# Dilated attention woven between its projections, last output weights rounded late, and dummy products at two expert fronts

## The chip, the cores and the metric

The kernel runs on one core of one Trainium2 chip. The metric is the device time of one execution in microseconds (us), the median of several. The engines are TensorE (PE, with its weight loads PEld), VectorE (DVE), ScalarE (ACT), GpSimd (POOL) and SyncE (SP), which issues most of the transfers.

## The reference

256 tokens of width 1024 go through two blocks, all in float32. The first has two layers, each with a token mixer and a mixture of experts, modulated by an adaLN vector; the mixers are an RWKV-7 layer and the dilated attention. The second block has four layers, each a mixer (sparse attention NSA, stick-breaking `sb`, a convolution, block attention `moba`) and an MLP. What the change touches, cut down:

```python
# dilated attention: three groups (window, dilation), 8 heads of 128
qkv = einsum('bsd,de->bse', h, w_qkv)            # 1024 -> 3 groups x (q, k, v) x 1024
for gi, (window, dil) in enumerate(((128, 1), (512, 4), (2048, 16))):
    # |t - s| <= window / 2 in steps of dil, ALiBi bias, softmax, and its log denominator
    o, lse = dilated_group(q[gi], k[gi], v[gi], slopes[gi], window, dil)
alpha = softmax(stack(lses), axis=0)             # groups merged by their denominators
out = sum(alpha * outs) @ w_o
# hierarchical experts: top-1 of 4 groups, top-2 of the 8 experts in it
g_logits = x @ router_g + router_g_b
e_logits = x @ router_e + router_e_b
out = sum over the 32 experts of gate * (silu(x @ w_gate) * (x @ w_up)) @ w_down
```

## The kernel before

**Products.** Every large product is emulated: weights and activations are split into a rounded part and a remainder (`wh` and `wl`, `hh` and `hl`), and three products per slice of 128 replace one (lines 862 to 864 when features come out on the partitions, 883 to 885 for tokens). Weights come as 1 MB tiles in a fixed order (`ORDER`) through `ring`, which SP fills (line 626). For a tile `q`, `prep(q)` on ScalarE rounds the tile (`wh<-ring`, line 1592), and `prep(q)` on VectorE makes the remainder (`wl<-ring,wh`, line 2189). `PREP = 2`: there are two buffers, so ScalarE can round the tile after next only when TensorE has done the present one. With some tiles an adaLN block (`ada_blocks`, 2.35 us on VectorE in the rows) is added, from which the modulations `ada4` and `ada5` are later summed by 32 products on TensorE (line 940).

**Programs.** Each engine has its own program written in order by hand, along one list of stages, `order`; waits are on semaphores. Nothing is reordered at run time: what stands behind a waiting instruction on its engine waits too. PSUM has banks in groups: "lo" (4 banks, projection tiles and scores), "flip" and "out" (2 each) and "hi" (4).

**The dilated attention.** `dilA` and `dilB` are 18 projection tiles each, for four heads: of the three groups' q, k and v, two tiles each (two heads in a tile). Behind `dilA` come `ada4` and `att_dilA`, then `dilB`, `ada5`, `att_dilB` and the output projection `dilo` of four tiles. An attention phase has 8 units, one for each head and half of the queries. A unit is a score of six products (S, line 1437) into two "lo" banks; masks on VectorE (`masked`: two additions of the bias, which POOL makes, and a maximum, lines 2195 and 2763); an exponential on ScalarE (`exps`); a scaling on VectorE (`scaled`, line 2192); six transposes (flip, F, line 1445), evicted by ScalarE (`flips`); and twelve output products (O, line 1454). ScalarE rounds a head's output into `hh` (`out`), and VectorE makes its remainder `hl` (`low_part`). Heads of the first half are kept in `hf` and turned into `hh` and `hl` at the start of `att_dilB`. In a phase TensorE runs two scores ahead:

```python
                for u in range(n):
                    if u + ahead < n:
                        scores(u + ahead)
                    flip(u)
                    if u:
                        outs(u - 1)
```

**sb and moba.** These have their attention units already between their 12 projection tiles: `SB_BEHIND` and `MOBA_BEHIND` list which S, F and O stand behind which tile. In moba, Q and K are normalized and rotated on VectorE (`normed`, `turned`, lines 2195 and 2189) when a tile is evicted; in its loop VectorE does `prep`, then the masks of the new scores, then `normed` and `turned`, then `scaled`. With the last tile, `prep` of the output projection's second tile is already issued.

**The experts' front.** A mixture (`moe0`, `moe1`) begins with a norm, then a router on TensorE: a bias product (line 1290), 32 products (line 1296), 16 transposes (line 1303), and a ranking (lines 1308 to 1312); VectorE makes from it a permutation, with which TensorE gathers the tokens (line 1316). Toward the end of the front the permutation is transposed (line 1395). At the norms before an MLP a helper already exists which issues products whose results nobody reads, `ones` by `mats`, 128x256 in fp32:

```python
            def kept_busy(count):
                for i in range(count):
                    mm(ps[:, 4 + i % 4, 0:S], ones, mats[:, 0:S], start=True, stop=True, skip_group_check=True)
```

The functions which the change touches, and what calls them:

Of the kernel before, what the change touches and what calls it, by code (L numbers as in the profile page):

```python
# [83 lines left out]
MOBA_BEHIND = {3: "S0", 4: "S1 F0", 5: "S2 F1", 6: "S3", 7: "O0 F2 S4", 8: "O1 F3 S5", 10: "O2 F4 S6 O3 F5 S7", 11: "O4 F6 O5 F7 O6 O7"}  # L84
# [50 lines left out]
def arrange(I):  # L135
# [31 lines left out]
    for half in range(2):  # L167
        for gi in range(3):
            for part in range(3):
                for pr in range(2):  # L170
                    dil.append(up(qkv[:, gi, part, 2 * half + pr]))
    conv = g["conv_w_in_2"][0].reshape(D, 2, 4, 256)
# [209 lines left out]
for _h in "AB":  # L382
    _plan(f"dil{_h}", 18)
    _plan("ada4" if _h == "A" else "ada5", 1)
    _plan(f"att_dil{_h}", 8 * 2, flip=8 * 2, out=4)
# [81 lines left out]
def build(nc, d, out_d):  # L467
    ctx = ExitStack()
    with ctx:
# [145 lines left out]
        order = ["norm_tm0", "ada0", "mix", "rwkv", "rwo", "moe0", "norm_tm1", "dilA", "ada4", "att_dilA", "dilB", "ada5", "att_dilB", "dilo", "moe1",  # L615
# [138 lines left out]
        def lin_of(name):  # L754

            out = []
            for j, (q, m) in enumerate(zip(range(Q0[name], Q0[name] + dict(ORDER)[name]), LIN[name])):
                j = SB_TILES[j] if name in ("sb", "moba") else j
# [19 lines left out]
        QKV_DONE = {"dilA": 1, "dilB": 2, "nsa": 3}  # L778
        ROTATED = {p: 1 + max(i for i, (ch, _) in enumerate(PAIRS["moba"]) if ch // 2 % 4 == p) for p in range(4)}
        HEAD0 = {"dilA": 0, "dilB": 4, "nsa": 0, "sb": 0, "moba": 0}  # L780
        NEXT = {"dilB": "dilo", "nsa": "nsao", "sb": "sbo", "moba": "mobao"}

# [55 lines left out]
        def _(pe):  # L838
# [83 lines left out]
            def kept_busy(count):  # L922

                for i in range(count):
                    mm(ps[:, 4 + i % 4, 0:S], ones, mats[:, 0:S], start=True, stop=True, skip_group_check=True)
# [360 lines left out]
            def experts(i):  # L1286
# [4 lines left out]
                   start=True, stop=False, skip_group_check=True)  # L1291
                for pr in range(4):
# [25 lines left out]

                pe.wait_ge(ev("m_P"), i + 1)
# [70 lines left out]
                for a in range(3):  # L1390
                    t = claim("y", y0 + 3 + a)
# [38 lines left out]
            def attention(name):  # L1430
                n, w_ = UNITS_OF[name], wide_of(name)

                def scores(u):
                    for i, parts in enumerate(scores_of(name, u)):
                        t = claim("lo", SCORE[name, u] if (name, u) in SCORE else LO["att_" + name] + w_ * u + i)
# [21 lines left out]
                if name in ("sb", "moba"):  # L1457
                    return scores, flip, outs
# [12 lines left out]
            def woven(name):  # L1471
                for (what, i), m in zip(WOVEN[name], range(LO[name], LO[name] + len(WOVEN[name]))):
# [5 lines left out]
                    elif what == "gate":  # L1478
                        nsa_gate()
                    else:  # L1480
                        nsa_compress()

# [79 lines left out]
            steps = {"ada0": lambda: ada("ada0"), "ada4": lambda: ada("ada4"), "ada5": lambda: ada("ada5"), "mix": mix, "rwkv": rwkv, "nsa": lambda: (woven("nsa"), nsa_compress_values()),  # L1562
# [4 lines left out]
            for name in order:  # L1567
# [6 lines left out]
                else:  # L1574
                    linears(name, "dil" if name in ("dilA", "dilB") else None)
# [3 lines left out]
        def _(act):  # L1579
# [334 lines left out]
            def linears(name):  # L1914
                for j, q, m, kind in lin_of(name):
                    ready(act, "lo", m)
                    if name in ("dilA", "dilB"):
                        g, part, pr = j // 6, j % 6 // 2, j % 2
                        dst = VV[:, 2 * g + pr] if part == 2 else QK[:, 8 * g + 4 * part + 2 * pr:8 * g + 4 * part + 2 * pr + 2]
                    else:  # L1920
                        dst = VV[:, j - 8] if j >= 8 else QK[:, 2 * j:2 * j + 2]
                    copy(dst, tile("lo", m).rearrange("p (a b) -> p a b", a=2)).then_inc(free("lo", m), 1)
                    prep(q + PREP)
                if name in ("dilA", "dilB"):
                    K(copy(MxDn[:, 79:80], col("c")))
                    act.sem_inc(ev("qkv_done"), 1)

            def attention(name):
# [35 lines left out]
                def out(u):  # L1964
# [5 lines left out]
                    if name == "dilA":  # L1970
                        copy(hf[:, h, :], tile("out", m)[:, 0:S]).then_inc(free("out", m), 1)
# [5 lines left out]
                if name == "moba":  # L1977
                    return exps, flips, out
                if name != "dilA":
# [1159 lines left out]
```

## Time and profile before

| What | us |
|---|---|
| median of 3 runs | 2961.51 |
| lowest and highest | 2958.55 and 2972.33 |
| the profiled execution | 2964.74 |
| its span | 2963.0 |
| TensorE busy in it | 2794.4 (94%) |
| VectorE busy | 2072.7 (70%) |
| ScalarE busy | 1625.3 (55%) |
| POOL busy | 159.1 (5%) |

A time in the rows counts from the start of the span; a row with x12 stands for twelve instructions that follow each other, with the time from the first one's start to the last one's end, and a number in brackets is the engine's idle time before it with what ended it.

### The profile page before, as it was taken

To read this page: it belongs to the slowest core of one execution; us is meant where nothing else is said; L and a number is where in the kernel's file an instruction comes from. 1 tells how busy PE (TensorE), PEld (TensorE's weight loads), DVE (VectorE), ACT (ScalarE), POOL (GpSimd) and SP (SyncE) were. 2 spreads that over 40 slices of the span, in tenths; PEclk is the share of its full clock that TensorE was granted. 3 is DMA by queue.
4 is the path that set the end of the run, shared out by engine and by line. 5 is a ranking of instruction groups with operands and counts; after the bars stand their busy time and mean duration, and the time that the engine had idled before them with its cause. 6 is when DMAs were issued, how large, how long until landed. Compare 5 with 4: busy or idle time off the path is not lost.

```text
span 2963.0 us, 54249 instructions
## 1 busy us (share of the span) xinstructions
PE 2794.4 (94%) x22705; PEld 2539.9 (86%) x22705; DVE 2072.7 (70%) x2586; ACT 1625.3 (55%) x2317; POOL 159.1 (5%) x164
## 2 busy tenths in 40 slices
PE   6889998999998999899999999999999989999999
PEld 5877777778877999878787889999999879998999
DVE  7768875899995556589998665556555785558554
ACT  2445543688884344378888454446444724445443
POOL 0024430000000020100000000000000000000000
PEclk8979998899998999899999999999999999999999
DMA  8501124599995736179998413553455404543453
GB/s 320 229 2 46 60 74 153 207 358 354 353 359 186 266 130 245 43 281 352 353 357 332 184 59 129 183 185 143 151 180 182 154 16 174 182 159 139 147 181 127
DMA packets 78262, 572.77 MB, mean 193 GB/s; under 512 B 8802, under 2 KB 8930, under 8 KB 9186
## 3 DMA queue, kind: packets, MB, share of 16 engines
q1 hardware_dynamic: 76752, 558.93, 50.8%
q10 hardware_dynamic: 1298, 10.83, 0.9%
q8 instruction: 156, 2.56, 0.3%
q14 instruction: 56, 0.46, 0.0%
HBM read 568.67 MB, written 1.05 MB: 192 GB/s over the span
## 4 chain that ended last, share of the span: by engine, by line
PE 83%; DVE 12%; ACT 3%; DMA 1%; issue 1%; DVEq 0%; SPq 0%; ACTq 0%; PEldq 0%
PE ps L1339 14%; PE ps L1263 12%; PE ps L862 9%; PE ps L864 9%; PE ps L863 9%; PE ps L1360 7%; DVE arena L2195 4%; DVE wl L2189 2%; DVE arena L2189 2%; PE ps L1454 1%; PE ps L885 1%; PE ps L883 1%; PE ps L884 1%; PE ps L989 1%; PE ps L1437 1%; DVE hl L2189 1%
## 5 line engine op out<-in xcount | busy, mean ns | idle before, releaser
L2189 DVE TENSOR_TENSOR wl<-ring,wh 128x1024 fp32r<-128x1024 f32 (+1 forms) x560 | 937.7, 1695 | 469.7 <-ACT wh L1592 463.6
L1592 ACT ACTIVATE wh<-ring 128x1024 fp32r<-128x1024 f32 (+1 forms) x560 | 788.5, 1431 | 500.7 <-PE ps L864 296.1
L862 PE MATMUL ps<-hh,wh 128*128 128x256 f32 x2208 | 638.2, 289 | 47.2 <-DVE hl L2189 40.1
L863 PE MATMUL ps<-hh,wl 128*128 128x256 f32 x2208 | 631.4, 286 | 0.0
L864 PE MATMUL ps<-hl,wh 128*128 128x256 f32 x2208 | 631.2, 286 | 0.0
L862 PEld LDWEIGHTS ps<-hh,wh 128*128 128x128 f32 x2208 | 430.8, 195 | 56.3 <-issue 37.6
L863 PEld LDWEIGHTS ps<-hh,wl 128*128 128x128 f32 x2208 | 431.1, 195 | 1.5 <-issue 1.4
L864 PEld LDWEIGHTS ps<-hl,wh 128*128 128x128 f32 x2208 | 430.6, 195 | 0.0
L1263 PE MATMUL ps<-hidh,wh 128*128 128x256 f32 x1024 | 289.8, 283 | 0.0
L1263 PE MATMUL ps<-hidh,wl 128*128 128x256 f32 x1024 | 289.8, 283 | 0.0
L1263 PE MATMUL ps<-hidl,wh 128*128 128x256 f32 x1024 | 289.8, 283 | 0.0
L1589 ACT ACTIVATE arena<-arena 128x256 f32<-128x256 f32 (+7 forms) x420 | 206.0, 495 | 64.7 <-DVE arena L2763 15.5
L1592 ACT ACTIVATE arena<-ps 128x512 f32<-128x512 f32 (+3 forms) x158 | 86.9, 550 | 273.5 <-PE ps L864 175.3
L1339 PE MATMUL ps<-wh,parts 128*128 128x512 f32 x656 | 225.6, 405 | 1.2 <-DVE parts L2189 1.2
L1339 PE MATMUL ps<-hh,parts 128*128 128x512 f32 x624 | 211.5, 400 | 0.0
L1263 PEld LDWEIGHTS ps<-hidl,wh 128*128 128x128 f32 x1024 | 196.6, 192 | 0.0
L1263 PEld LDWEIGHTS ps<-hidh,wl 128*128 128x128 f32 x1024 | 196.6, 192 | 0.0
L1263 PEld LDWEIGHTS ps<-hidh,wh 128*128 128x128 f32 x1024 | 196.6, 192 | 0.0
L2189 DVE TENSOR_TENSOR hl<-ring,hh 128x1024 fp32r<-128x1024 f32 x160 | 189.6, 1219 | 3.9 <-ACT hh L1592 3.4
L1592 ACT ACTIVATE hh<-ring 128x1024 fp32r<-128x1024 f32 x160 | 168.3, 1061 | 35.0 <-PE ps L1339 30.9
L2195 DVE SCALAR_TENSOR_TENSOR arena<-ps,arena 128x512 f32<-128x512 f32 (+4 forms) x134 | 81.2, 619 | 110.9 <-PE ps L864 83.2
L1339 PEld LDWEIGHTS ps<-wh,parts 128*128 128x128 f32 x656 | 123.3, 188 | 28.4 <-issue 2.0
(275 smaller groups left out, 4951.5 us busy)
## 6 DMA issues: line engine op xcount, KB each, us to landing
ring<-in_stream SPq DMA_DIRECT2D x532, 1024.0 KB, 4.9
arena<-in_wcmp ACTq DMA_DIRECT2D x2, 2048.0 KB, 10.3
arena<-in_lora ACTq DMA_DIRECT2D x1, 2048.0 KB, 9.8
arena<-in_atm ACTq DMA_DIRECT2D x1, 1762.0 KB, 10.0
x<-in_xT ACTq DMA_DIRECT2D x1, 1024.0 KB
out<-x SPq DMA_DIRECT2D x1, 1024.0 KB, 3.9
arena<-in_rwm ACTq DMA_DIRECT2D x1, 736.0 KB, 12.8
cols<-in_cols ACTq DMA_DIRECT2D x1, 715.0 KB
```

Of the source, the lines that this page charges most:

```text
L862: mm(out, w[0], h[0], start=first, stop=False)
L863: mm(out, w[1], h[0], start=False, stop=False)
L864: return mm(out, w[0], h[1], start=False, stop=last)
L883: mm(o, a[0], W[0][:, k, :], start=k == 0, stop=False)
L884: mm(o, a[1], W[0][:, k, :], start=False, stop=False)
L1263: last = mm(o, W[a][:, f, c * P:(c + 1) * P], H[b][:, f, :], start=False, stop=False, skip_group_check=True)
L1339: last = mm(t, h[a][:, k, :], w[c][:, k, :], start=part == 0 and k == 0 and n == 0, stop=part == 1 and k == 3 and n == 2)
L1360: last = mm(t[n], h[a][:, f, :], w[c][:, f, 512 * n:512 * n + 512], start=e % INNER == 0 and f == 0 and j == 0, stop=e % INNER == INNER - ...
L1589: return nc.scalar.activation(out, in_, f, scale=scale, bias=bias, **k)
L1592: return nc.scalar.activation(out, in_, ACT.Copy)
L2189: return v.tensor_tensor(out, a, b, op)
L2195: return v.scalar_tensor_tensor(out, a, s, b, o1, o2)
```

## The change

The dilated projections are ordered by pairs of heads: for each pair the q and k tiles of all three groups, then the v tiles. The 16 units are put behind single tiles (`DIL_BEHIND`: S, F, O, half A or B, unit) in one stage `dil`, in which each engine has one loop over the 36 tiles; the products of `ada4` stand behind tile 17, those of `ada5` before the last flip. VectorE does for each tile the scaling of the units scored behind the tile before, `prep`, the masks of the newly scored units, and the adaLN block. The rounded heads of the first six are kept in `hf` until the end.

In `dil`, `sb` and `moba`, `prep` of the output projection's second tile is issued behind the units, no longer at the last tile. In moba the units move by about one tile, and VectorE normalizes and turns before the masks. At the experts' fronts `kept_busy` is called three times: 8 products behind the router's bias product, 9 before the wait for the permutation, and 7 before the last transposes.

```diff
+DIL_TILES = [6 * g + 2 * part + pr for pr in range(2) for parts in ((0, 1), (2,)) for g in range(3) for part in parts]
+DIL_BEHIND = {7: "SA0", 8: "FA0", 9: "OA0 SA1", 10: "FA1", 11: "OA1 SA2", 12: "FA2", 13: "OA2 SA3", 14: "FA3", 15: "OA3 SA4", 16: "FA4", 17: "SA5",
+              18: "OA4 FA5", 19: "OA5 SA6", 20: "FA6", 21: "OA6 SA7", 22: "FA7", 23: "OA7", 24: "SB0", 25: "FB0", 26: "SB1", 27: "OB0 FB1",
+              28: "OB1 SB2", 29: "FB2", 30: "OB2 SB3", 31: "FB3", 32: "OB3", 33: "SB4", 34: "FB4 SB5", 35: "FB5 SB6 OB4 SB7 OB5 FB6 OB6 FB7 OB7"}
-MOBA_BEHIND = {3: "S0", 4: "S1 F0", 5: "S2 F1", 6: "S3", 7: "O0 F2 S4", 8: "O1 F3 S5", 10: "O2 F4 S6 O3 F5 S7", 11: "O4 F6 O5 F7 O6 O7"}
+MOBA_BEHIND = {4: "S0", 5: "F0 S1", 6: "F1 S2", 7: "O0 F2 S3", 8: "O1 F3 S4", 9: "S5", 10: "O2 F4 O3 F5 S6 S7", 11: "O4 F6 O5 F7 O6 O7"}
...
-        order = ["norm_tm0", "ada0", "mix", "rwkv", "rwo", "moe0", "norm_tm1", "dilA", "ada4", "att_dilA", "dilB", "ada5", "att_dilB", "dilo", "moe1",
+        order = ["norm_tm0", "ada0", "mix", "rwkv", "rwo", "moe0", "norm_tm1", "dil", "dilo", "moe1",
...
+                kept_busy(8)
...
+                kept_busy(9, claim("lo", LO[f"gather{i}"]))
                 pe.wait_ge(ev("m_P"), i + 1)
...
+                    if a == 2:
+                        kept_busy(7, claim("up", JOBS * i + 1))
```

The loop `dilated` on TensorE:

```diff
+            def dilated():
...
+                for i, (name, j, q, m, kind) in enumerate(lins):
+                    linear(q, m, kind, parts_of="dil" if i == 0 else None)
+                    for what, of, u in DIL_BEHIND[i]:
+                        scores, flip, outs = heads[of]
+                        if what == "S":
+                            evicted(of, 14 + u // 4)
+                            scores(u)
+                        elif what == "F":
+                            if (of, u) == ("dilB", 7):
+                                ada("ada5")
+                            flip(u)
+                        else:
+                            evicted(of, 16 + u // 4)
+                            outs(u)
+                    if i == 17:
+                        ada("ada4")
```

On ScalarE:

```diff
+            def dilated():
...
+                    copy(dst, tile("lo", m).rearrange("p (a b) -> p a b", a=2)).then_inc(free("lo", m), 1)
+                    if i < 35:
+                        prep(q + PREP)
+                    else:
+                        for n in range(3):
+                            copy(hh[:, 2 * n:2 * n + 2, :], hf[:, 2 * n:2 * n + 2, :]).then_inc(hh_ready, 1)
+                    for what, of, u in DIL_BEHIND[i]:
+                        exps, flips, out = heads[of]
+                        {"S": exps, "F": flips, "O": out}[what](u)
+                prep(Q0["dilo"] + 1)
```

On VectorE:

```diff
+            def dilated():
...
+                    if i == 35:
+                        break
+                    for of, u in scored:
+                        heads[of][1](u)
+                    prep(q + PREP)
+                    for of, u in new:
...
+                        heads[of][0](u)
+                    scored = new
+                    if i == 18:
+                        modulation("ada4")
+                    if i < 34:
+                        ada_blocks(ADA_BEHIND[q + PREP])
+                masked, scaled, low_part = heads["dilB"]
+                scaled(5)
+                masked(6)
+                masked(7)
+                scaled(6)
+                scaled(7)
+                for n in range(3):
+                    dve.wait_ge(hh_ready, 4 * VER["dilo"] + n + 1)
+                    tt(hl[:, 2 * n:2 * n + 2, :], hf[:, 2 * n:2 * n + 2, :], hh[:, 2 * n:2 * n + 2, :].bitcast(F32), SUB).then_inc(h_ready, 1)
+                low_part(5)
+                prep(Q0["dilo"] + 1)
+                modulation("ada5")
+                low_part(7)
```

The loop of sb, alike on ScalarE and VectorE, and then that of moba on VectorE:

```diff
-                    prep(q + PREP)
+                    if i < 11:
+                        prep(q + PREP)
...
+                prep(Q0["sbo"] + 1)
...
-                        prep(Q0[name] + j + PREP)
-                        for u in scored:
-                            masked(u)
+                        if j < 11:
+                            prep(Q0[name] + j + PREP)
                         if j - 1 in tiles:
                             normed(tiles.index(j - 1))
                             turned(tiles.index(j - 1))
+                        for u in scored:
+                            masked(u)
                         for u in scored:
                             scaled(u)
...
+                    prep(Q0["mobao"] + 1)
```

## Rows read from the trace of the kernel before

**Rows 1.** The chain that ended last, shares of the span by engine (page, part 4)

```profile
PE 83%; DVE 12%; ACT 3%; DMA 1%; issue 1%; DVEq 0%; SPq 0%; ACTq 0%; PEldq 0%
```

**Rows 2.** Windows: length; busy PE, PEld, DVE, ACT, POOL; PEclk; DMA share; GB/s

```profile
1028.86:1065.61 36.75, 33.88 (x227) 30.92 (x225) 24.88 (x42) 19.49 (x38) 22.08 (x24) 0.91 0.17 60
1065.61:1169.37 103.76, 103.76 (x868) 103.76 (x866) 55.99 (x25) 41.23 (x36) 0.00 (x0) 1.00 0.66 243
1169.37:1207.66 38.29, 32.52 (x226) 29.50 (x225) 26.98 (x49) 21.03 (x41) 16.55 (x18) 0.96 0.17 57
2672.40:2747.62 75.22, 65.38 (x486) 59.69 (x485) 59.50 (x97) 44.90 (x82) 0.00 (x0) 1.00 0.36 127
508.90:529.30 20.40, 15.81 (x66) 15.05 (x67) 12.80 (x44) 4.88 (x7) 0.00 (x0) 0.50 0.00 0
2089.40:2092.60 3.20, 3.20 (x14) 2.93 (x13) 0.85 (x2) 0.77 (x2) 0.00 (x0) 0.50 0.89 328
```

**Rows 3.** Timeline of a projection tile: start, us, engine line op [idle before <-releaser]

```profile
1088.73 0.28 PE L883 MATMUL ps<-wh,hh 128*128 128x256 f32 x1
...
1089.42 1.90 ACT L1592 ACTIVATE wh<-ring 128x2048 fp32r<-128x2048 f32 x1
...
1091.36 2.29 DVE L2189 TENSOR_TENSOR wl<-ring,wh 128x2048 fp32r<-128x2048 f32 x1 [3.47 <-ACT wh L1592]
...
1093.56 2.35 DVE L2195 SCALAR_TENSOR_TENSOR arena<-ring,small,arena 128x2048 f32<-128x2048 f32 x1
```

**Rows 4.** Timeline of units in the first attention phase

```profile
1047.40 0.82 PE L1445 MATMUL ps<-mats,arena 128*128 128x128 f32 x6
...
1048.06 1.50 PE L1454 MATMUL ps<-arena 128*128 128x128 f32 x12
...
1049.40 1.46 PE L1437 MATMUL ps<-arena 128*128 128x256 f32 x6
...
1057.15 1.02 DVE L2195 SCALAR_TENSOR_TENSOR arena<-ps,arena 128x512 f32<-128x512 f32 x2 [0.27 <-PE ps L1437]
...
1059.32 0.94 ACT L1589 ACTIVATE arena<-arena 128x768 f32<-128x768 f32 x1 [0.23 <-DVE arena L2763]
...
1060.58 0.72 DVE L2192 TENSOR_SCALAR arena<-arena 128x768 f32<-128x768 f32 x1
```

**Rows 5.** Timeline, the modulation's products (ada5)

```profile
1169.37 3.63 PE L940 MATMUL ps<-mats,arena 128*128 128x1 f32 x32
```

**Rows 6.** Timeline of VectorE in moba, normalizing and turning a pair

```profile
2687.61 0.74 DVE L2195 SCALAR_TENSOR_TENSOR arena<-arena,cols 128x512 f32<-128x512 f32 x1
...
2688.50 2.82 DVE L2189 TENSOR_TENSOR arena<-arena 128x512 f32<-128x512 f32 x4
```

**Rows 7.** Timeline of the last outputs in sb and in moba

```profile
2086.23 2.29 DVE L2189 TENSOR_TENSOR wl<-ring,wh 128x2048 fp32r<-128x2048 f32 x1 [4.05 <-ACT wh L1592]
...
2089.00 2.60 PE L1454 MATMUL ps<-arena 128*128 128x256 f32 x8 [3.27 <-DVE hl L2189]
...
2746.32 1.55 PE L1454 MATMUL ps<-arena 128*128 128x256 f32 x8 [3.56 <-DVE hl L2189]
```

**Rows 8.** Timeline of TensorE at the experts' fronts (moe0; the last row moe1)

```profile
504.67 1.02 PE L905 MATMUL ps<-arena,mats 128*128 128x256 f32 x4
...
510.23 7.05 PE L1296 MATMUL ps<-cols,arena 128*128 128x36 f32 x32 [2.21 <-DVE arena L2192]
...
525.92 0.79 PE L1316 MATMUL ps<-parts,hh 128*128 128x512 f32 x1 [3.26 <-DVE parts L2192]
...
551.35 0.69 PE L1395 MATMUL ps<-mats,parts 128*128 128x128 f32 x2 [1.99 <-ACT parts L1592]
...
1277.36 0.69 PE L1395 MATMUL ps<-mats,parts 128*128 128x128 f32 x2 [0.55 <-ACT parts L1592]
```

**Rows 9.** Timeline of a norm, before and after POOL starts (917.80)

```profile
916.09 0.88 DVE L2195 SCALAR_TENSOR_TENSOR arena<-x,small,arena 128x256 f32<-128x256 f32 x2 [2.91 <-ACT arena L1589]
...
917.54 1.01 DVE L2195 SCALAR_TENSOR_TENSOR arena<-x,small,arena 128x256 f32<-128x256 f32 x2
```

More of the change, by code:

```diff
@@ L171, in arrange @@
                     dil.append(up(qkv[:, gi, part, 2 * half + pr]))
+    dil = [dil[18 * half + j] for half in range(2) for j in DIL_TILES]
     conv = g["conv_w_in_2"][0].reshape(D, 2, 4, 256)
@@ L381, with _plan_dil @@
 _plan("norm_tm1", 1)
[L382 to L385, printed above, removed]
+def _plan_dil():
+    _plan("dilA", 0)
+    _plan("dilB", 0)
+    LIN["dilA"], LIN["dilB"] = [], []
+    for i in range(36):
+        LIN["dilA" if i < 18 else "dilB"].append(_c["lo"])
+        _c["lo"] += 1
+        for what, name, u in DIL_BEHIND[i]:
+            if what == "S":
+                SCORE[name, u] = _c["lo"]
+                _c["lo"] += 2
+        if i == 17:
+            _plan("ada4", 1)
+        if i == 35:
+            _plan("ada5", 1)
+    for name in ("dilA", "dilB"):
+        _plan("att_" + name, 0, flip=8 * 2, out=4)
+_plan_dil()
 _plan("dilo", 4)
@@ L1481, in woven, with evicted @@
                         nsa_compress()
+            def dilated():
+                heads = {name: attention(name) for name in ("dilA", "dilB")}
+                lins = dil_tiles()
+                tile_of = {(name, j): m for name, j, q, m, kind in lins}
+                def evicted(name, j):
+                    m = tile_of[name, j]
+                    pe.wait_ge(free("lo", m), m // 4 + 1)
+                for i, (name, j, q, m, kind) in enumerate(lins):
+                    linear(q, m, kind, parts_of="dil" if i == 0 else None)
+                    for what, of, u in DIL_BEHIND[i]:
+                        scores, flip, outs = heads[of]
+                        if what == "S":
+                            evicted(of, 14 + u // 4)
[7 more added lines that the diff above has]
+                            outs(u)
+                    if i == 17:
+                        ada("ada4")
             def block_attention():
@@ L1969, in out @@
                     act.wait_ge(ev(name + "_out"), u + 1)
-                    if name == "dilA":
-                        copy(hf[:, h, :], tile("out", m)[:, 0:S]).then_inc(free("out", m), 1)
+                    if name == "dilA" or (name == "dilB" and u < 4):
+                        K(copy(hf[:, HEAD0[name] + h, :], tile("out", m)[:, 0:S]))
+                        act.sem_inc(free("out", m), 1)
                     else:
@@ L2738, in accumulate @@
                 gathered_in(name)
-            def only_prep(name):
-                for j in range(dict(ORDER)[name] - (name in RESIDUAL)):
-                    prep(Q0[name] + j + PREP)
-                    if name in ("dilA", "dilB"):
-                        ada_blocks(ADA_BEHIND[Q0[name] + j + PREP])
+            def dilated():
+                heads = {name: attention(name) for name in ("dilA", "dilB")}
+                scored = []
+                for i, (name, j, q, m, kind) in enumerate(dil_tiles()):
+                    new = [(of, u) for what, of, u in DIL_BEHIND[i] if what == "S"]
+                    if i == 35:
+                        break
+                    for of, u in scored:
+                        heads[of][1](u)
+                    prep(q + PREP)
+                    for of, u in new:
+                        if of == "dilB" and u < 3:
+                            ready(dve, "flip", FLIP0["att_dilA"] + 2 * (6 + u if u < 2 else 5) + 1)
+                        heads[of][0](u)
[17 more added lines that the diff above has]
+                low_part(7)
             def attention(name):
@@ L2866, in stick @@
                             low_part(u)
+                prep(Q0["sbo"] + 1)
             def woven(name):
@@ L2904, in woven @@
                                 low_part(u)
+                    prep(Q0["mobao"] + 1)
                     return
```

81 lines of the change are left out of this document (31 added, 50 removed).

## The prediction

> **What bounds the kernel now.** I read the chain that ended last first [rows 1]: TensorE carries 83% of it, VectorE 12%, ScalarE 3%. So a change pays where TensorE stands idle or at half clock, and costs where it adds such time. Next the table of stretches [rows 2]. The dilated projections (second row) have no hole: 103.76 us busy of 103.76 at clock 1.00, 5.76 us for each of 18 tiles. The two attention phases (first and third row) last 36.75 and 38.29, together 75.04 us, with holes and moments of half clock. The block attention has 75.22 us, 65.38 of them busy, so 9.84 of waits. An expert front runs its router at clock 0.50 for the whole of the fifth row. Last the timelines of one tile, one unit and the places that are moved [rows 3 to 9].
>
> **What there is to win in the dilated part.** On TensorE a unit is a flip, an output and a score [rows 4]: flip to output 0.66, output to score 1.34, and a score 1.46 less 0.16 of latency (a flip has 0.82 for its pitch of 0.66), so 1.30; together 3.30, for 16 units 52.8. The modulation's products take 3.63 less latency, 3.5, twice 7.0 [rows 5]. That is 59.8 of the 75.04, and 15.2 us is all that perfect covering could give back.
>
> **What the new order makes of it.** Let 0 be the end of a projection tile; the next tile's first product starts there. ScalarE rounds the tile after next from +0.69 to +2.59, VectorE makes its remainder from +2.63 to +4.92, and an adaLN block, where there is one, takes 2.35 more [rows 3]. In the new program VectorE comes to a unit's masks only behind that remainder. They take 2.17 (from the first addition at 1057.15 to the exponential at 1059.32), and the exponential and the scaling another 1.98, to 1061.30 [rows 4]. So the flip is ready at 4.92 + 2.17 + 1.98 = +9.05. Where an adaLN block stands behind the masks (tiles 1 to 15 odd, 19 to 33), VectorE reaches the scaling only at 4.92 + 2.1 + 2.35 = 9.4, and with 0.72 for it the flip is ready at about +10.15. TensorE has just one tile between a score and its flip: it is there at 1.30 + 5.76 = +7.06, or at +8.40 where an output goes too. The waits, one for each flip:
> - A0 and B4, score alone with adaLN block: 10.15 - 7.06 = 3.1 each, 6.2.
> - A1 to A4, A6, A7, output and score, with block: 10.15 - 8.40 = 1.75 each, 10.5.
> - B0, score alone without block: 2.0. B1 to B3, with an output: 0.65 each, 2.0.
> - A5: none, ada4's 3.5 us of products stand before its flip.
>
> That is 20.7. Behind tile 35 the last units follow each other without tiles: the flip of B5 waits 9.05 - 7.06 = 2.0, and its eviction on ScalarE comes behind three pairs of rounded heads and holds the last outputs by 1.3 twice, 4.6 together. Then `dilo`. Its first tile needs the last head's remainder, which VectorE now makes behind `prep(dilo+1)`; ScalarE starts that rounding after the last head is evicted. Rounding the head and its remainder are some 0.4 each (an estimate: an eighth of a weight's elements, 0.24 and 0.29, and a start), the weights take 1.90, their remainder 2.29 [rows 3], the modulation some 0.7: 5.7 us after the last output, while six of the tile's eight slices, 2.16 us, can go first. That leaves 3.5. Sum: 59.8 + 20.7 + 4.6 + 3.5 = 88.6 against 75.04, **+13.6**.
>
> **The clock there.** The same eight output products took 2.60 us behind an idle time of 3.27 us and 1.55 behind one of 3.56 [rows 7]; the granted clock in the first was 0.50 (sixth row of [rows 2]). An idle time of some 3 us is thus answered by half clock sometimes. A stretch at half clock, 3.2 us in that row, costs about half its length, 1.6. Five places have 3 us or more (A0, B4, the end, `dilo`, and ada4, where the third row of [rows 2] already has 0.96 on the mean): between 0 and 8 us, I take 5.
>
> **POOL beside VectorE.** The biases, which POOL makes, now run beside adaLN blocks. A pair of additions took 0.88 us before POOL started and 1.01 beside it [rows 9]. With 0.13 to 0.2 for each of the units with a stall I take 1.5. 
>
> **Block attention (moba).** What can go is the 9.84 of waits: for the scores' operands, since normalizing and turning Q and K come before the masks now, and 3.56 at the end for a remainder [rows 7]. What comes: the masks now lie behind 0.74 + 2.82 us of that work [rows 6], and while ScalarE takes their exponentials VectorE has nothing to fill. The tile after next is rounded here about 5.2 after a tile's end (4.92 plus a square); then 3.7, and for a unit of half the dilated one's width, by estimate from its 2.17, 0.94 and 0.72 [rows 4], masks 1.3, exponentials 1.0, scaling 0.8: the flip is ready near +12.0, and TensorE, with two sums of squares, a score and a tile, is there at about +8.3. Flips of 0, 1, 2 wait 3.6, 3.2 and 3.45, those of 3 and 4 nothing (no Q or K is turned then), that of 5 behind tile 10 5.4, since three units are masked and scaled in one go: 15.65, with 0.5 at the end 16.1. Less the 9.84 of today: **+6**. The smaller durations in this are the least sure; if each flip comes 2 us sooner it is -2, and with half clock behind the 5.4 it is +9.
>
> **Weights rounded late (sb).** Now the rounding and the remainder of the heads wait behind those of a weight (1.90 on ScalarE, then 2.29 on VectorE until 2088.52) that `sbo` needs only as its second tile, and TensorE idles 3.27 [rows 7]; then it runs at half clock. Without that weight the last outputs can start as soon as TensorE has made the two before, at about 2085.6 instead of 2089.00, and the clock holds: -3.4, 1.05 for the eight products, and some 0.4 of `sbo`'s first tile, **-4.85**. The cover: the weight is then ready some 5 us after the last outputs, 1 us before `sbo`'s second tile wants it. If it is gone, that microsecond is lost. In moba the same move is in the 0.5 above.
>
> **Dummy products at two fronts.** One 128x256 fp32 product is two records, four of which take 1.02, so 0.43 a product once pipelined. Eight (3.4) stand in a gap of 2.21 before the router, which costs 1.2; nine (3.8) in one of 3.26 before the gathers, 0.6 more; seven (3.0) before the last transposes, where the gaps are 1.99 and 0.55, 1.0 to 2.45 [rows 8]. The third set begins before its gap does and can fill idle time of its neighbours; I take 1.2. What they can win: the whole stretch is at clock 0.50 with 15.81 us busy (fifth row of [rows 2]), 7.05 of it the router [rows 8]; at full clock that is 7.9 less, the router's 3.5 first. Whether eight products hold the clock no row shows, for this stretch has none now. The bounds are 7.9 - 1.8 = 6.1 won and nothing won for 1.8 + 1.2 = 3.0 spent; since the router comes directly behind dense products I take two thirds of the 7.9, 5.3 - 3.0 = 2.3 for a front, **-4.6** for both (from -12 to +6).
>
> **Sum.** 20 + 6 - 4.85 - 4.6 = +16.5, on the profiled execution's 2964.74 us: 2981. That execution was 3.2 above the median of the runs shown, 2961.51, so a median of about **2978**. About 0.5%, 14.8 us, is what a measurement of this kernel can tell from no change.
>
> **Rivals.**
> 1. *The masks and exponentials stay hidden behind the tile* (the other side: faster). It is so if VectorE comes to the masks at once, or if TensorE's queue reaches the flips 2 to 3 us later than I have it; the point is a flip ready before +7.06, or +8.40 with an output. For it: in the phases of units alone, with the same chain for each, TensorE is busy 33.88 of 36.75 and 32.52 of 38.29 [rows 2]. Against it: the remainder of 2.29 us before the masks, which depends on ScalarE's 1.90 after the tile's end [rows 3]. Then the dilated part gives back some 8 of its 15.2, moba 6 of its 9.84, sb 4.85, the fronts 4.6: 2938.
> 2. *The waits are there, but the fronts hold the full clock and no stall loses it.* -12 at the fronts and nothing for the clock in the dilated part: 2978 - 7.4 - 5 = about 2966.
> 3. *Each wait of 1.75 us or more is answered with half clock.* Some 15 more waits in dilated and moba at 1.6 each, 24 less the 5 counted: about 2997. For it the 0.50 behind 3.27 us of idle [rows 2, 7]; against it the 3.56 us behind which the products ran at full speed.
> 4. *The dummy products do nothing*, the router stays at 0.50: +6 in place of -4.6, 2989, inside the range.
>
> **How the numbers follow.** Case as worked out, 62%: 2967 to 2991, likeliest 2978. Rival 2: 20%. Rival 1: 10%. Rival 3: 8%. The range leaves out rival 1 and the top of rival 3, 15% or so, plus a little of the tails: 2955 to 2993. Faster (below 2946.7) is rival 1 and a sliver of rival 2: 0.11. Within 0.5% (to 2976.3) is most of rival 2 and two fifths of the main case: 0.43. Slower: 0.46.
>
> **What would show it.** In the dilated part of the profile after, flips (L1445 now) should wait about 1.75 us for the scaling eight or so times and 3 us twice, and the tiles between should stay at 5.76. If these waits are below 0.5, rival 1 holds. The dilated part, from the first tile to `dilo`, should take about 20 us more than before; moba from its fourth tile's end to its output projection 81 instead of 75.22; `sbo` should start 4 to 5 us sooner. In the fronts the stretch from norm to gather shows whether the granted clock rises above 0.50 during the router. Wrong I would be above all by the order in which VectorE reaches masks, adaLN blocks and scaling.

## The result and the profile after

The changed kernel takes 2981.76 us (median of 10 runs, 2976.11 to 2985.84), the kernel before 2962.36 in as many runs on the same chip: a ratio of 1.0062, 95% interval 1.0052 to 1.0073. It is slower, 3.8 us above the forecast of 2978 and inside its range.

TensorE has a smaller share of the chain that ended last than in [rows 1], VectorE, ScalarE and "issue" a larger one:

```profile
PE 80%; DVE 13%; ACT 4%; issue 2%; DMA 1%; DVEq 0%; SPq 0%; ACTq 0%; PEldq 0%
```

On TensorE both kernels have the same 4544 products of weight remainders (those held in `wl`). The start of the first such product of a stage marks the same point of the work in both traces, and its distance to the next stage's mark is the stage's time (the dilated stage from its second tile):

| Stage | before | after | difference |
|---|---|---|---|
| RWKV, which no edit touches | 336.47 | 329.97 | -6.5 |
| moe0, front to its first gathered product | 32.71 | 29.02 | -3.7 |
| moe0, the first experts | 46.08 | 51.21 | +5.1 |
| moe0, the other experts | 347.83 | 347.05 | -0.8 |
| dilated projections and attention | 276.81 | 289.42 | +12.6 |
| `dilo` | 22.67 | 28.98 | +6.3 |
| moe1, front | 32.62 | 32.33 | -0.3 |
| moe1, the first experts | 46.07 | 49.67 | +3.6 |
| moe1, the other experts | 344.74 | 343.11 | -1.6 |
| `sb` with `sbo` | 112.42 | 108.01 | -4.4 |
| `moba` | 101.24 | 112.20 | +11.0 |

Everything else is within 0.9 us a stage. The first line is the granted clock: in that stage TensorE is busy 305.3 us at a mean clock of 0.93 before, and 295.0 at 0.96 after. I take it for chance, which no run shows: over the twelve profiles of this study the stage took 330.0 four times and 335.4 to 337.9 eight times; the four have all three sets of dummy products, but so have two of the eight. The dilated part doesn't depend on it: in the six profiles that have this stage unaltered, it took, with `dilo`, 17.5 to 19.1 us more than before. The spans differ by 2982.7 - 2963.0 = 19.7, the medians by 19.4.

Windows of four stages (columns as in [rows 2]), first the kernel before, for bounds that [rows 2] doesn't have:

```profile
931.05:1207.86 276.81, 268.17 (x2130) 262.19 (x2129) 163.85 (x141) 122.51 (x149) 38.63 (x42) 0.98 0.54 198
1207.86:1230.53 22.67, 22.67 (x190) 22.67 (x190) 10.71 (x11) 7.31 (x6) 0.00 (x0) 1.00 0.27 94
2646.59:2747.82 101.23, 90.62 (x681) 83.55 (x681) 76.56 (x115) 59.31 (x98) 0.00 (x0) 1.00 0.36 127
2004.18:2091.61 87.43, 83.38 (x665) 81.64 (x665) 56.08 (x67) 52.05 (x74) 0.00 (x0) 0.99 0.42 153
```

The changed kernel, the same four, then a piece of the dilated stage and three of moba:

```profile
924.31:1213.74 289.43, 269.37 (x2131) 263.71 (x2130) 158.89 (x136) 118.34 (x145) 67.86 (x42) 0.98 0.52 186
1213.74:1242.72 28.98, 26.18 (x190) 25.97 (x190) 13.68 (x15) 9.48 (x8) 0.00 (x0) 0.86 0.31 111
2655.36:2767.56 112.20, 96.08 (x682) 88.93 (x681) 75.30 (x114) 57.16 (x97) 0.00 (x0) 0.92 0.32 113
2017.81:2101.31 83.50, 82.60 (x666) 81.06 (x665) 53.97 (x66) 50.48 (x73) 0.00 (x0) 1.00 0.43 152
964.51:1051.00 86.49, 77.81 (x623) 75.87 (x621) 48.77 (x41) 36.41 (x44) 33.69 (x15) 1.00 0.55 195
2700.00:2703.40 3.40, 3.40 (x15) 3.21 (x15) 1.80 (x1) 3.28 (x5) 0.00 (x0) 0.50 0.02 5
2720.40:2727.20 6.80, 5.34 (x23) 5.16 (x24) 4.09 (x7) 4.21 (x10) 0.00 (x0) 0.50 0.08 13
2751.20:2758.00 6.80, 3.29 (x12) 2.93 (x13) 3.52 (x8) 4.75 (x10) 0.00 (x0) 0.50 0.09 36
```

In the dilated stage TensorE is idle 8.6 us before and 20.1 after; in moba the idle time grows by 5.5 us and the busy time by 5.5 too, at a mean clock of 0.92. TensorE's waits in the dilated stage and `dilo`, and then in moba, of the changed kernel (what waited and for what; us in total, times, longest; lines have moved: L1476 is the flip, L1485 the outputs, L1468 the scores, L889 a tile's first product):

```profile
PE ps L1476 <- DVE arena L2250: 17.6, 13, 2.8
PE ps L889 <- DVEq L2916: 2.8, 1, 2.8
PE ps L1485 <- issue: 1.5, 1, 1.5
PE ps L1485 <- ACTq L2026: 1.0, 1, 1.0
```

```profile
PE ps L1476 <- DVE arena L2250: 15.2, 4, 6.2
```

Four of these waits in the timeline, the flips of A0, A1 and A6 and `dilo`'s first tile:

```profile
974.53 0.87 PE L1476 MATMUL ps<-mats,arena 128*128 128x128 f32 x6 [2.82 <-DVE arena L2250]
...
991.00 0.77 PE L1476 MATMUL ps<-mats,arena 128*128 128x128 f32 x5 [1.47 <-DVE arena L2250]
...
1077.18 0.87 PE L1476 MATMUL ps<-mats,arena 128*128 128x128 f32 x6 [0.40 <-DVE arena L2250]
...
1219.35 0.58 PE L889 MATMUL ps<-hh,wh 128*128 128x256 f32 x1 [2.80 <-DVEq L2916]
```

The flips stand behind the scaling on VectorE (L2250), as the forecast had it, A0's twice as long as A1's; `dilo`'s tile stands behind the last head's remainder (L2916). TensorE in the front of moe0 (L952 are the dummy products, L1324 the router, L1389 the first expert's last products):

```profile
500.55 3.72 PE L952 MATMUL ps<-mats 128*128 128x256 f32 x16
504.11 2.76 PE L1324 MATMUL ps<-cols,arena 128*128 128x36 f32 x24
507.15 1.08 PE L1324 MATMUL ps<-cols,arena 128*128 128x36 f32 x8 [0.28 <-DVE arena L2250]
...
539.98 4.55 PE L952 MATMUL ps<-mats 128*128 128x256 f32 x14
...
552.30 0.50 PE L1389 MATMUL ps<-wh,hidh 128*128 128x512 f32 x1 [1.76 <-DVE hidl L2247]
```

The router now takes 3.84 us where it took 7.05 [rows 8]; the third set takes 4.55 in place of a gap of 1.99 [rows 8].

### The profile page after: what moved, and what is told of

Read it like the earlier page. It is cut to its first block, busy times and chain, and to the rows that moved or that the text cites. A ratio compares the mean times of both kernels' runs of the same rounds, so it can differ in the third digit from the quotient of the medians.

```text
span 2982.7 us, 54465 instructions
## 1 busy us (share of the span) xinstructions
PE 2803.8 (94%) x22801; PEld 2549.7 (85%) x22801; DVE 2072.0 (69%) x2585; ACT 1622.8 (54%) x2315; POOL 188.4 (6%) x164
## 3 DMA queue, kind: packets, MB, share of 16 engines
HBM read 568.67 MB, written 1.05 MB: 191 GB/s over the span
## 4 chain that ended last, share of the span: by engine, by line
PE 80%; DVE 13%; ACT 4%; issue 2%; DMA 1%; DVEq 0%; SPq 0%; ACTq 0%; PEldq 0%
PE ps L1368 14%; PE ps L1290 12%; PE ps L889 9%; PE ps L891 9%; PE ps L890 9%; PE ps L1389 7%; DVE arena L2253 5%; DVE wl L2247 2%; ACT wh L1649 2%; DVE arena L2247 2%; PE ps L1016 1%; ACT arena L1646 1%; PE ps L1485 1%; DMA ring<-in_stream 1%; DVE under L2247 1%
## 5 line engine op out<-in xcount | busy, mean ns | idle before, releaser
L889 PE MATMUL ps<-hh,wh 128*128 128x256 f32 x2208 | 642.8, 291 | 47.7 <-DVE hl L2247 39.0
L889 PEld LDWEIGHTS ps<-hh,wh 128*128 128x128 f32 x2208 | 433.1, 196 | 56.9 <-issue 36.2
## 6 DMA issues: line engine op xcount, KB each, us to landing
arena<-in_wcmp ACTq DMA_DIRECT2D x2, 2048.0 KB, 10.3
```

The source lines that it names most:

```text
L889: mm(out, w[0], h[0], start=first, stop=False)
```

## The experiments

Each starts from the changed kernel. Where a time of the whole is given with a ratio, that is to the kernel before, run beside it on the same chip; the stages are read as in the table above, from one profile of each kernel. Experiments 2, 4, 5 and 7 were run once, so nothing is said of their whole time.

**1. Masks first in the dilated stage.**

```diff
-                    for of, u in scored:
-                        heads[of][1](u)
-                    prep(q + PREP)
                     for of, u in new:
...
                         heads[of][0](u)
-                    scored = new
+                    prep(q + PREP)
+                    for of, u in new:
+                        heads[of][1](u)
...
-                scaled(5)
```

> In the dilated stage VectorE masks the newly scored unit before it makes the remainder of the weights, and scales it directly behind that remainder, ahead of the adaLN block; nothing else differs from the changed kernel. Theory (VectorE's order makes the flips wait): the masks end 3.7 us after a tile, the remainder 5.9, the scaling 6.8, before TensorE comes at 7.06, so the 13 waits of 17.6 us at the flips fall below 2 us, the half clock behind the first long one goes too, and the whole is about 20 to 23 us faster than the changed kernel, near 2960. Rival (one tile between score and flip is too short for the chain, whatever VectorE's order, because ScalarE rounds weights before it takes the exponential): waits of about 1 us stay at most flips and the whole gains less than 8 us.

The stage took 268.79 us, 20.6 less than in the changed kernel and 8.0 less than in the kernel before. `dilo`, which still waits for the last head's remainder, took 27.79, so that both together are only 2.9 us shorter than before. The two as windows, and their waits:

```profile
920.46:1189.25 268.79, 265.01 (x2130) 261.76 (x2129) 158.16 (x136) 118.67 (x145) 80.67 (x42) 0.98 0.54 200
1189.25:1217.04 27.79, 25.29 (x191) 25.09 (x190) 13.68 (x15) 9.48 (x8) 0.00 (x0) 0.90 0.32 114
```

```profile
PE ps L889 <- DVEq L2913: 2.5, 1, 2.5
PE ps L1485 <- issue: 1.5, 1, 1.5
PE ps L1476 <- DVE arena L2250: 1.3, 1, 1.3
PE ps L1485 <- ACTq L2026: 1.0, 1, 1.0
```

Twelve of the thirteen flips wait no more; what is left is the tail, where no tile follows. One tile between score and flip is enough, and ScalarE's order is not to blame. The whole took 2968.54 (ratio 1.0009, 0.9995 to 1.0024), 13 us below the changed kernel's median and not the 20 to 23 expected. The profiled execution of 2953.77 was the fastest of its ten; what the others lost, and in which stage, no profile shows. By the granted clock RWKV differs by up to 8 us from profile to profile and a front of the experts by 5, which would be enough, but that it was these isn't shown.

**2. Scaling ahead of the adaLN block, masks still behind the remainder.**

```diff
-                    for of, u in scored:
-                        heads[of][1](u)
                     prep(q + PREP)
...
-                    scored = new
+                    for of, u in new:
+                        heads[of][1](u)
...
-                scaled(5)
```

> In the dilated stage VectorE still masks behind the remainder of the weights, but scales each unit ahead of the adaLN block instead of behind it. Theory (both the remainder and the adaLN block stand in the way, and their shares add): flips that had a block in the way fall to the waits of those that had none in the changed kernel, 1.74 us for a score alone and 0.40 with an output: A0, B0, B4 1.74 each, A1 to A4, A7 and B1 to B3 about 0.4 each, and B6's 1.28 as it is; together about 10 where the changed kernel has 17.6, so the dilated stage is some 7.5 us shorter than the changed kernel's 289.4, near 282. Rival (the block alone is to blame): no flip waits over 0.5 us. Rival (the remainder alone is): no change.

```profile
PE ps L1476 <- DVE arena L2250: 10.7, 14, 1.7
```

The waits are 10.7 us where 10 were expected, at 1.74 for a score alone, 0.39 or 0.40 with an output, and 0.69 and 1.28 for B5 and B6 in the tail. The stage took 279.93, 9.5 less where 7.5 were expected: besides the waits TensorE's busy time fell by 2.7, with 5.7 us at 0.50 in place of 12.2. So of the 17.6 us the adaLN block's place makes 6.9, and the remainder's place nearly all the rest. The two rivals, either of them alone, fall.

**3. Block attention: old order and old places, late weight kept.**

```diff
...
+MOBA_BEHIND = {3: "S0", 4: "S1 F0", 5: "S2 F1", 6: "S3", 7: "O0 F2 S4", 8: "O1 F3 S5", 10: "O2 F4 S6 O3 F5 S7", 11: "O4 F6 O5 F7 O6 O7"}
...
+                        for u in scored:
+                            masked(u)
                         if j - 1 in tiles:
                             normed(tiles.index(j - 1))
                             turned(tiles.index(j - 1))
-                        for u in scored:
-                            masked(u)
```

> In the block attention VectorE's order (masks before normalizing and turning) and the places of the units are those of the kernel before; the late rounding of the output projection's second tile stays. Theory (the new order makes the flips wait 15.2 us, and three of the waits bring half clock): the stretch of the block attention falls from some 86 to about 72 us, below the 75.22 of before, because the wait of 3.56 us at its end is gone with the late rounding; the whole is some 14 us faster than the changed kernel, near 2968. Rival (the late rounding, or the clock by itself, costs the time there): the stretch stays within 3 us of the changed kernel's.

The stage took 97.96, 14.2 below the changed kernel and 3.3 below the kernel before; the wait at its end is gone. The whole: 2971.34 where 2968 was expected, ratio 1.0022 (1.0005 to 1.0039).

**4. Block attention: old order, new places** (the second half of the diff above alone).

> In the block attention the units keep their new places, but VectorE masks before it normalizes and turns, as in the kernel before. Theory (order and places both cost: the masks come 3.7 us sooner, the scaling only some 1 us sooner, since it still stands behind the turning): flips wait about 11 us in place of 15.2, the stage falls from 112.2 to about 107; the other 9 us down to the 98.0 with old order and old places are the places'. Rival (the order alone): the stage falls to 98 to 100. Rival (the places alone): it stays above 111.

The stages of experiments 3 and 4:

```profile
2648.17:2746.13 97.96, 90.89 (x682) 83.81 (x681) 74.78 (x114) 57.59 (x97) 0.00 (x0) 1.00 0.36 129
```

```profile
2656.37:2758.25 101.88, 93.20 (x681) 86.90 (x681) 74.73 (x114) 57.86 (x97) 0.00 (x0) 0.97 0.34 124
```

I expected 107; it was 101.9, with flip waits of 7.8 us in three places and a clock of 0.97. So 10.3 of the 14.2 are the order's, with the new places kept, and 3.9 the places'; neither rival, the order alone or the places alone, holds. What the new order costs at the old places no run shows. My 1 us for each flip was too little: with the masks ahead, ScalarE takes the exponentials while VectorE normalizes and turns, and the scaling finds them done. In the changed kernel VectorE stood idle for them behind the masks (1.05 us at 2699.03).

**5. Stick-breaking: the weight rounded early again** (on ScalarE and VectorE alike).

```diff
-                    if i < 11:
-                        prep(q + PREP)
+                    prep(q + PREP)
...
-                prep(Q0["sbo"] + 1)
```

> In the stick-breaking attention alone the output projection's second tile is rounded with the last projection tile again, as in the kernel before. Theory (the late rounding is what won there): the stage goes back from 83.5 to about 87.4 us and the output projection from 24.5 to 25.0, 4.4 together. Rival (something else in that stage, as the clock's phase): within 1 us of the changed kernel's.

The stage took 87.70 and `sbo` 24.72; the wait of before is back:

```profile
PE ps L1485 <- DVE hl L2245: 3.3, 1, 3.3
```

Together that is 112.42 us, as before the change: the late rounding alone wins the 4.4 us.

**6. No third set of dummy products.**

```diff
-                    if a == 2:
-                        kept_busy(7, claim("up", JOBS * i + 1))
```

> The third set of dummy products (seven before the last transposes of the permutation, in both mixtures) is left out. Theory (it is longer than the gap that it stands in, 4.55 and 4.63 us where the gap was 1.99 and 0.55): the experts' first products come about 2.5 to 3 us sooner in each mixture, the whole about 5 us faster than the changed kernel, near 2977. Rival (it holds the clock for the first expert): without it these products run at half clock and lose as much, the whole is within 1.5 us.

The first experts took 46.03 and 45.93 where the changed kernel took 51.21 and 49.67, as before the change; 0.9 and 0.2 us of this are given back by the other experts (347.94 and 343.35). The set cost 4.3 us in moe0 and 3.5 in moe1, more than I expected. TensorE around that place, first without the set, then in the changed kernel:

```profile
546.38 0.69 PE L1424 MATMUL ps<-mats,parts 128*128 128x128 f32 x2 [1.99 <-ACT parts L1647]
...
547.72 1.05 PE L1368 MATMUL ps<-hh,parts 128*128 128x512 f32 x2
...
554.80 0.47 PE L1389 MATMUL ps<-wh,hidh 128*128 128x512 f32 x1
```

```profile
545.05 0.62 PE L1368 MATMUL ps<-hh,parts 128*128 128x512 f32 x2
```

The gap of 1.99 us is there again, and the wait of 1.76 for the first expert's remainder is gone. The rival is right in its first half: without the set the first expert's products do run at 0.50 (1.05 us for two in place of 0.62, until 551.6). But from the last transposes to the first product of L1389 that costs only 0.5 us, 8.42 in place of 7.93, since with the set TensorE waits there for VectorE, and the clock falls behind that wait (3.4 us at 0.50 from 553.0).

How much the set costs differs with the clock: the first experts took 46.5 to 51.3 us in moe0 and 48.0 to 49.7 in moe1 in the six profiles that have it, and 45.9 to 46.5 in both in the six that don't. The whole took 2980.6 (1.0051, 1.0033 to 1.0068), 1 us below the changed kernel and not the 5 expected; by the whole alone the rival would stand. Its RWKV stage was at 336.9 in the profile, 6.9 above the changed kernel's, and the spread of the runs (2967.55 to 2987.28) hides a few us.

**7. No dummy products at all** (the other two calls of `kept_busy` are left out too).

> All three sets of dummy products at the experts' fronts are left out; the rest is the changed kernel. Theory (the first two sets hold the clock for the router and the gathers, and win what the router's half clock cost): from the last token projection before the mixture to the experts' first product it takes 32.7 us again, where the changed kernel took 29.0 in the first mixture and 32.3 in the second. Rival (the difference is chance in the clock's phase): it stays near 29 in the first.

moe0's front took 32.63 again, moe1's 31.72. With the first two sets, over the nine profiles that have them, moe0's took 27.3 to 32.5 and moe1's 27.5 to 32.5, at three levels (some 27.4, 29.1 and 32.4) by where the granted clock fell. The six fronts without any took 31.7 to 32.8, and 12 of the 18 with the sets are below 29.2, which speaks against chance alone. The sets win between nothing and 5 us in a front; the clock still falls at the router or the transposes in some of the executions.

**8. The three edits and the tail together.** Experiments 1, 3 and 6, and

```diff
                 low_part(5)
-                prep(Q0["dilo"] + 1)
                 modulation("ada5")
                 low_part(7)
+                prep(Q0["dilo"] + 1)
```

> The three edits together (masks first in the dilated stage, the block attention's old order with the late rounding, no third set of dummy products), and at the end of the dilated stage VectorE makes the last heads' remainders before that of the output projection's second tile. Theory: 21 + 14 + 5 and some 4 for the tail (its wait of 2.80 us and the half clock behind it) less than the changed kernel, about 2938, that is some 24 us or 0.8% faster than the kernel before. Rival (the places have something in common, such as the weights' stream, that gives part of it back): above 2950.

2943.08 where 2938 was expected, ratio 0.992 (0.990 to 0.994): faster than both. The wait of 2.80 us at `dilo` is gone, but the dilated stage took 274.89, 6.1 more than in experiment 1, at the same waits: its last 14.4 us were granted 0.50 (4.7 in experiment 1), among them ada5's products, 6.83 us where they take 3.63 [rows 5].

**9. ada5's products ahead of flip B6.**

```diff
-                            if (of, u) == ("dilB", 7):
+                            if (of, u) == ("dilB", 6):
```

> As the run of the three edits and the tail together, and ada5's products stand before the flip of B6 instead of that of B7. Theory (at the end of the dilated stage TensorE waits 1.28 us for that flip and 1.47 for the outputs behind it; the products can stand there): some 2 us less than that run's 2943 and less half clock at the end, near 2940, about 0.8% below the kernel before. Rival (the chain through ScalarE sets the end, so that a wait of the same size comes behind the next flip): within 1 us of that run in the dilated stage.

Its dilated stage and `dilo`, and its waits there:

```profile
928.22:1198.66 270.44, 268.15 (x2130) 264.93 (x2129) 158.35 (x138) 118.67 (x145) 80.67 (x42) 0.97 0.54 199
1198.66:1221.45 22.79, 22.79 (x191) 22.79 (x191) 13.42 (x13) 9.49 (x8) 0.00 (x0) 0.99 0.40 141
```

```profile
PE ps L1483 <- issue: 1.3, 1, 1.3
PE ps L1483 <- ACTq L2024: 1.0, 1, 1.0
```

The flip's 1.28 is covered and the stage is 4.4 us shorter than in experiment 8, 1.5 of it in waits and the rest by the clock (16.8 us at 0.50 in place of 21.2). The whole is the same, 2942.37 (0.9929, 0.9913 to 0.9945), where 2940 was expected. In the profiled execution, 2946.85 and the slowest of the six, both fronts were at their slow level, 32.5, and in that of experiment 8 at the fast one, some 27.4; where the other five lost the gain no profile shows.

**10. Experiment 9 without any dummy products.**

> The same without any dummy products at the fronts. Theory (the first two sets win between 0.2 and 5 us in each mixture, by the phase of the clock): about 6 us slower than with them, near 2946. Rival (the first experts give it back): within 2 us.

2947.18 (0.9941, 0.9923 to 0.9959). The medians differ by 4.8 us, near the 6 expected, but the intervals overlap: that the first two sets pay in the whole is likely and not shown.

## Why the prediction was right, and where its terms were off

**The dilated part: right, +18.9 for +20, with errors that offset each other.** The waits came where they were put and for the reason given. A0 and B4 waited 2.82 and 2.81 (3.1 forecast), A1 to A4 and A7 1.47 or 1.46 (1.75), B0 1.74 (2.0), B1 to B3 0.40 (0.65): each a quarter of a microsecond under, so the chain was taken that much too long. A6 waited 0.40 in place of 1.75, since the first block of ada5, which stands behind its masks, took 1.28 us and not 2.34; B5 did not wait at all. With the tail and `dilo`'s 2.80 that is 22.9 us of waits, against 28.8 in the working, 5.9 too many. Experiments 1 and 2 show the two causes, remainder and adaLN block, both ahead on VectorE.

**Its clock: the term was half of what it cost.** The working compares with the 75.04 us of before, which already hold before's half clock, so its 5 us stand for all the half clock after. That was 20.5 us at 0.50 (10.2 before), 18.7 of them busy, a cost of 9.3. Then 59.8 + 22.9 + 9.3 is 17.0 above the 75.04, and 1.9 of the 18.9 no term has. Waits 5.9 too long and 1.5 for POOL made up for the clock: that the sum came so near is in part luck. The falls were at ada4, in the tail and at `dilo`. A0 and B4 lost none: from A0's score to ada4, with waits of 2.82 and four of 1.47, the granted clock was 1.00 (fifth window of the changed kernel). So rival 3's "each wait" is refuted. But in the five other profiles of the unaltered stage the clock fell at A0 once and behind B4 three times, at the same waits; behind those of 1.47 before ada4 it never did.

**POOL: the term of 1.5 us was wrong.** The adaLN blocks lost nothing on VectorE, and two remainders 0.17 us each; see the last section.

**moba: the mechanism right, the term too small, +11 for +6.** The flips of 0, 1, 2 and 5 waited 3.88, 1.65, 3.47 and 6.22, together 15.2 against 15.65 forecast, though the single ones were put at 3.6, 3.2, 3.45 and 5.4. What was mis-sized is the clock: I gave it a place only in the upper end, and it fell behind three of the four waits. Work of 12.0 us (3.40, 5.34 and 3.29) ran at 0.50, which costs 6.0. Experiment 4 adds that the order, more than the new places, makes the waits.

**sb: right, -4.4 for -4.85**, shown by experiment 5.

**The fronts: wrong in sign in this pair of profiles, +2.3 for -4.6.** The first two sets won in moe0 3.7 us and next to nothing in moe1 (0.3), where 3.5 each was forecast (5.3 less 1.8). The step that failed is the third set: I took 1.2 us a front, and it cost 4.3 and 3.5 (experiment 6). It ran partly at half clock (until 542.7 in moe0), and the first expert's products behind it then waited 1.76 us for VectorE. The better bound, -12, leaves this set out; with its 1.2 it is -9.8. A single pair doesn't settle the sum: in the five other profiles with all three sets the same rows took from 6.0 less to 6.3 us more than before, by where the clock fell.

The errors of moba and of the fronts, 5 and 7 us too low, are offset in this pair of profiles by the 6.5 that RWKV took less and 1.6 in the remaining stages. The forecast of the whole is nearer than its parts, and that is luck.

## What to carry to other kernels

When work is moved behind another engine's stage, write down the in-order list of every engine that it passes: here the same units between the same tiles lost 12.6 us with the masks queued behind a weight's remainder and the scaling behind an adaLN block, and won 8.0 with both ahead (18.9 lost and 2.9 won with `dilo`). A weight that is needed two tiles later shouldn't stand ahead of a remainder that is needed at once. A wait has two prices, its length and the half clock that may follow, and dummy products that are longer than their gap cost the difference: the first two sets, 3.7 and 4.1 us in gaps of 2.2 and 3.3, won it back in 12 of 18 fronts by the clock that they held, the third did not.

## What the runs showed of the hardware

**VectorE and POOL.** Two groups of the dilated stage beside each other, adaLN blocks and scaling on VectorE and the biases on POOL; first the kernel before, where no adaLN block met a bias, then the changed one, where seven of fourteen do (busy us, mean ns, idle before):

```profile
L3078 POOL TENSOR_SCALAR arena<-arena 128x256 f32<-128x256 f32 x42 | 38.6, 922 | 234.0 <-DVE arena L2763 232.0
...
L2195 DVE SCALAR_TENSOR_TENSOR arena<-ring,small,arena 128x2048 f32<-128x2048 f32 x14 | 32.8, 2345 | 0.0
...
L2192 DVE TENSOR_SCALAR arena<-arena 128x768 f32<-128x768 f32 x16 | 11.6, 727 | 0.6
```

```profile
L3158 POOL TENSOR_SCALAR arena<-arena 128x256 f32<-128x256 f32 x42 | 67.9, 1616 | 208.8 <-DVE arena L2847 207.0
...
L2253 DVE SCALAR_TENSOR_TENSOR arena<-ring,small,arena 128x2048 f32<-128x2048 f32 x14 | 32.8, 2344 | 0.0
...
L2250 DVE TENSOR_SCALAR arena<-arena 128x768 f32<-128x768 f32 x16 | 9.9, 620 | 0.6
```

One such meeting in the changed kernel, A1's; the three biases of the POOL row took 3.15, 0.85 and 2.83 us:

```profile
987.88 2.34 DVE L2253 SCALAR_TENSOR_TENSOR arena<-ring,small,arena 128x2048 f32<-128x2048 f32 x1
...
988.04 6.96 POOL L3158 TENSOR_SCALAR arena<-arena 128x256 f32<-128x256 f32 x3 [10.00 <-DVE arena L2847]
...
992.00 2.29 DVE L2247 TENSOR_TENSOR wl<-ring,wh 128x2048 fp32r<-128x2048 f32 x1 [1.06 <-ACT wh L1649]
```

In the changed kernel the adaLN blocks took 2341 to 2343 ns in the seven meetings and 2343 to 2347 otherwise; POOL's biases went from 922 ns to 1616. The first bias here started 0.16 us after an adaLN block and took 3.15 us, the third 0.17 after a weight's remainder and took 2.83; the second, for which VectorE had nothing long until its last 0.1 us, took 0.85. So it is POOL that waited, for the whole of VectorE's instruction. The Trainium skill ("SBUF — State Buffer", section "SBUF: two separate sides") says that whichever starts first holds the lock for its whole instruction. For a bias behind VectorE's instruction this agrees; the other way round it doesn't: two remainders that started 0.08 us after a bias took 2.46 and 2.47 us in place of 2.29, 0.17 more, while the bias ran for 0.77 more. In the prediction I set the rule against the wrong engine. It cost nothing here, since a bias is made a unit ahead.

The scaling met biases in both kernels (14 of 16 in the changed one), and its mean went from 727 ns to 620. It took 692 to 801 ns in the eleven cases, all in the kernel before, in which a bias started during it or at most 0.09 us ahead, and 619 to 622 in all others.

**Idle time and clock.** In the changed kernel waits of 2.82 and 2.81 us in the dilated stage were followed by full clock, and one of 3.56 in moba [rows 7] before too; those of 3.27 in sb [rows 7] and of 3.88, 3.47 and 6.22 in the changed moba by 0.50. The same wait can go either way: one of 2.81, B4's, was followed by 0.50 in three of six profiles of the same stage, and one of 1.47 in the tail by 0.50 in experiment 8 and by 1.00 in the changed kernel. The 32 thin products of ada5 (one column each) were granted 0.50 in experiment 8 and took 6.83 us.
